# A hybrid decoder block on eight cores: weights in 1 MB pieces in four slots, wider casts, the next tile's v around the second norm's transposes, constants on ScalarE's queue

**Profile.** The page is one execution under the profiler, slowest core; times in us unless marked ns, Lnnn a source line. Parts: engine busy times, 40 slices in busy tenths (PEclk is TensorE's granted clock), DMA queues, the critical chain, the costliest instruction groups (busy, mean ns, idle before and its releaser), DMA issues.

```text
span 2876.8 us, 42628 instructions; the slowest of 8 cores (2865.8 to 2876.8 us)
## 1 busy us (share of the span) xinstructions
PE 2551.6 (89%) x14800; PEld 1398.7 (49%) x14800; DVE 1248.1 (43%) x2163; ACT 1319.4 (46%) x2623; POOL 239.3 (8%) x288
## 2 busy tenths in 40 slices
PE   3887705999999999999999899899999999999997
PEld 1443403555555555555555555555554555555553
DVE  3664401534534444444444354453453453444443
ACT  3764402545435435544544544455454454543542
POOL 2331012000100100100100100100100000010010
PEclk9998957999999999999999999999999999999999
DMA  8999999774564565556456457457556456456454
GB/s 172 160 184 149 205 106 160 211 226 152 174 211 163 177 199 178 176 184 211 159 184 227 141 193 228 149 167 237 162 172 224 155 176 225 154 171 211 147 174 150
DMA packets 195052, 518.15 MB, mean 180 GB/s; under 512 B 17697, under 2 KB 77163, under 8 KB 194852
## 3 DMA queue, kind: packets, MB, share of 16 engines
q1 hardware_dynamic: 125428, 445.45, 49.0%
q0 software_dynamic: 69424, 69.97, 15.8%
HBM read 536.56 MB, written 55.61 MB: 206 GB/s over the span
## 4 chain that ended last, share of the span: by engine, by line
PE 78%; issue 9%; ACT 6%; POOL 2%; DVE 2%; DMA 2%; SPq 0%; DVEq 0%; POOLq 0%; ACTq 0%
PE ps L381 41%; PE ps L401 29%; PE ps L423 2%; POOL wsc L1363 1%; ACT xn L981 1%; DVE xc L1273 1%; DMA px<-xp 1%; ACT pxn L851 1%; POOL xn L1402 1%; PE ps L553 1%; PE ps L674 1%; PE ps L675 1%; PE ps L432 0%; DMA wsl<-wsc 0%; DVE pcum L1142 0%
## 5 line engine op out<-in xcount | busy, mean ns | idle before, releaser
L381 PE MATMUL ps<-Fm,wsl 128*128 128x384 bf16 (+1 forms) x7392 | 1251.6, 330 | 15.2 <-DVE Fm L1104 9.3
L381 PEld LDWEIGHTS ps<-Fm,wsl 128*128 128x128 bf16 x7392 | 725.0, 98 | 528.3 <-issue 48.0
L401 PE MATMUL ps<-wsl,Fm 128*128 128x512 bf16 x2640 | 580.7, 379 | 2.1 <-POOL Fm L1400 1.7
L401 PEld LDWEIGHTS ps<-wsl,Fm 128*128 128x128 bf16 x2640 | 257.4, 98 | 302.2 <-issue 3.3
L1051 ACT ACTIVATE a_e<-ps,colv 128x384 f32<-128x384 f32 x242 | 160.9, 669 | 284.1 <-PE ps L381 283.4
L1320 DVE SCALAR_TENSOR_TENSOR a_e<-ps,colv,a_e 128x384 f32<-128x384 f32 x242 | 148.4, 613 | 251.0 <-ACT a_e L1051 250.9
L401 PE MATMUL ps<-wsl,sg 128*128 128x512 bf16 x1056 | 231.5, 379 | 1.6 <-issue 0.9
L423 PE MATMUL ps<-identb,xn 128*128 128x128 bf16 x792 | 65.3, 247 | 175.4 <-POOL xn L1394 110.0
L990 ACT ACTIVATE sg<-ps 128x384 bf16<-128x384 f32 x176 | 85.2, 491 | 283.8 <-PE ps L381 283.6
L401 PEld LDWEIGHTS ps<-wsl,sg 128*128 128x128 bf16 x1056 | 102.8, 98 | 123.7 <-issue 4.6
L1035 ACT ACTIVATE xn<-hb 128x512 bf16<-128x512 f32 x66 | 41.6, 630 | 245.4 <-DVE hb L1308 239.2
(11 more groups left out here) (159 smaller groups left out, 2597.1 us busy)
## 6 DMA issues: line engine op xcount, KB each, us to landing
wsl<-wsc SPq DMA_DIRECT2D x796, 512.0 KB, 3.6
y<-hb POOLq DMA_DIRECT2D x11, 1536.0 KB, 11.7
px<-xp SPq DMA_DIRECT2D x8, 2048.0 KB, 20.3
wsc<-w_in POOLq DMA_DIRECT2D x28, 512.0 KB, 49.1
hb<-xf POOLq DMA_DIRECT2D x9, 1536.0 KB, 11.2
wsc<-w_up POOLq DMA_DIRECT2D x22, 512.0 KB, 40.4
wsl<-wsc SPq DMA_DIRECT2D x22, 256.0 KB, 2.9
wsc<-w_down POOLq DMA_DIRECT2D x10, 512.0 KB, 62.6
```

The costliest lines, as they stand in the source:

```text
L381: ins = pe.matmul(psb[u.b][:, 0:TT], wp[:, k, jc * 128:(jc + 1) * 128], src[:, k, 0:TT], start=(k == 0), stop=(k == 7))
L401: ins = pe.matmul(psb[us[b].b][:, 0:512], src[:, b * 128:(b + 1) * 128], wp[:, kk, :], start=(kc == 0), stop=(last and kk == nk - 1))
```

**Timings so far.**

| | us |
|---|---|
| median of 3 runs | 2877.76 (2875.52 to 2878.67) |
| the profiled execution's own time | 2878.38 |
| its span, core 5 (first to last instruction) | 2876.8 |
| spans of the eight cores | 2865.8 to 2876.8 |
| granted share of TensorE's clock, by core | 0.959 to 0.964 |

**Task.**

```python
u = rms_norm(h, norm_mix_g)
q, k, v, r, a_lr, c_in, g_gla, g_conf = split(u @ w_in)
log_a = log_sigmoid(a_lr @ w_alpha_up + b_alpha) / 16
o = gla_chunked(q * 128 ** -0.5, k, v, log_a)      # S_t = diag(a_t) S_{t-1} + k_t^T v_t
br_gla = (rms_norm(o, gla_norm_g) * silu(r)) @ w_gla_o
c = layer_norm(causal_dwconv(c1 * sigmoid(c2), conf_dw_w))   # 31 taps
br_conf = silu(c) @ w_conf_o
h = h + (sigmoid(g_gla) * br_gla + sigmoid(g_conf) * br_conf) @ w_out
u = rms_norm(h, norm_ffn_g)
a, b = split(u @ w_up)                              # 2 x 2816 columns
h = h + (silu(causal_dwconv(a, ffn_dw_w)) * b) @ w_down
return rms_norm(h, final_norm_g)
```

**Modification.**

- Pieces are twice as wide: 512 columns x 8 row blocks, 1 MB, 39 of them; `NSLOT` = 4. A cast group has two pieces, and in the prefix one or two groups are issued for each prefix tile in place of one.
- The next tile's v is computed in the tile before: the first half between wo and tru2, the second between tru2 and ua. Its first half is evicted by VectorE (ahead of tru2's evictions), its second by ScalarE (behind them). For this the next tile's first norm and its transposes 'tru' move ahead of wo, and the rows lie in a buffer of their own, `Fu`. In tile 0 v follows alpha_proj.
- `r`, `c2`, `c1` and `v` fill one bank after the other (`as_blocks`) and not three at a time.
- 'alr' stays in SBUF (`pwa`). `xc` shares its place with `kTs` and `sTs`; squares of the attention go to `xn`. The conv evictions into `Fm[0]` wait for `u2_tail`.
- At the start, the first prefix tile comes in four loads with a semaphore each, the constants and the table are issued on ScalarE's queue, the conv weights are made inside the prefix, GpSimd no longer waits for `identb` and `negb` but for the second prefix tile, ScalarE waits for `negb` later, and the fourth slot is loaded only when the prefix's last rows are scaled.

```diff
-NSLOT = 5
+NSLOT = 4
...
-    cast_group = [0 if p < 3 else 1 + (p - 3) // 4 for p in range(NP)]
+    cast_group = [0 if p < 2 else 1 + (p - 2) // 2 for p in range(NP)]
...
+        names = [nm for nm in full_names[1:] if nm not in v_names]
+        at_v = names.index(('ua', 0))
+        return names[:at_v] + (v_names if ti + 1 < NFULL else []) + names[at_v:]
...
+            def as_blocks(tag, g, gg, wp, srcf, nb):
+                for b in range(nb):
+                    u = take(tag, g, gg, b)
+                    for kc in range(8):
+                        ins = pe.matmul(psb[u.b][:, 0:512], srcf[:, kc, b * 128:(b + 1) * 128], wp[:, kc, :],
+                                        start=(kc == 0), stop=(kc == 7))
+                    ins.then_inc(filled[u.b], 1)
+                piece_done(u)
...
+            def v_half(g, gg):
+                if gg == 0:
+                    for cp in range(4):
+                        wait_drained('tru', g, cp)
+
+                as_blocks('v', g, gg, piece(('v', gg)) if g else cur['v', gg], Fu, NB)
...
+                ws_chunks('go', g, range(8), Fm[1], TT, [('trog', g, cp) for cp in range(4)])
+                ws_chunks('co', g, range(8), Fm[0], TT, [('ctr', g, cp) for cp in range(4)])
+                if ti + 1 < NFULL:
+                    head_transposes(ti + 1)
...
+                    as_group(('wo', g, gg), gg, [('wo', gg)], mg_src, NB, [8])
+                if ti + 1 < NFULL:
+                    v_half(g + 1, 0)
+                transposes('tru2', g, NB, (xn_done, 2 * NB * ti + (3 if ti + 1 < NFULL else 2) * NB))
+                if ti + 1 < NFULL:
+                    v_half(g + 1, 1)
                 for i in range(11):
-                    wp = piece(('ua', i))
+                    if i % 2 == 0:
+                        wpa, wpb = piece(('ua', i // 2)), piece(('ub', i // 2))
...
-                if ti + 1 < NFULL:
-                    head_transposes(ti + 1)
...
+            act.wait_ge(rows_zero, 1)
+            for r_, nr, n_, src in vrows:
+                act.dma_start(out=vecs[r_:r_ + nr, 0, 0:n_], in_=src).then_inc(cst_in, 16)
+            act.dma_start(out=Tw[:, :], in_=tw_d[:, :]).then_inc(cst_in, 16)
+            act.wait_ge(id_in, 16)
             act.activation(out=identb[:, :], in_=identf[:, :], func=AF.Copy).then_inc(identb_done, 1)
-            act.wait_ge(negb_done, 1)
...
+                if ti:
+                    act.wait_ge(u2_tail, ti)
                 for cp in range(4):
                     u = U['ctr', g, cp]
...
+                if ti + 1 < NFULL:
+                    head_norm(ti + 1)
+                    evict_transposes('tru', g + 1, NB, R_G1, Fu)
+                    act.wait_ge(*full('tru', g + 1, 3))
...
                 evict_transposes('tru2', g, NB, R_G2, Fm[0])
                 if ti + 1 < NFULL:
-                    head_norm(ti + 1)
+                    v_evict(g + 1)
...
+                if more:
+                    evict_transposes('tru', g + 1, NB, R_G1, Fu)
                 for gg in range(2):
                     for b in range(NB):
                         u = U['wo', g, gg, b]
...
+                if more:
+                    v_evict(g + 1)
                 evict_transposes('tru2', g, NB, R_G2, Fm[0])
...
             cast(0)
-            pool.wait_ge(identb_done, 1)
-            pool.wait_ge(negb_done, 1)
+            pool.wait_ge(px_in[1], 16)
             cast(1)
             p_scale(0)
...
-                cast(i + 3)
-            for gi in range(NPT + 3, ncast):
+                for gi in range(3 + i + i // 2, 4 + i + (i + 1) // 2):
+                    cast(gi)
+            for gi in range(3 + NPT + NPT // 2, ncast):
                 cast(gi)
             pool.wait_ge(*prefix_over())
...
-            stream(4)
+            stream(NSLOT - 1)
+
+            sp.wait_ge(pxn_done, PB * (NPT - 1))
+            stream(NSLOT)
             sp.wait_ge(*prefix_over())
```

More of the change, by code:

```diff
@@ L151, in build_program @@
     NFULL = nfull_blocks // NB
-    v_names = [('v', g, kh) for g in range(2) for kh in range(2)]
+    v_names = [('v', g) for g in range(2)]
     def tile_names(ti):
[L156 to L160, removed]
+        names = [nm for nm in full_names[1:] if nm not in v_names]
+        at_v = names.index(('ua', 0))
+        return names[:at_v] + (v_names if ti + 1 < NFULL else []) + names[at_v:]
+    order = [pid[n] for n in v_names] + [pid[n] for ti in range(NFULL) for n in tile_names(ti)]
+    first_use = [p not in order[:i] for i, p in enumerate(order)]
     with ExitStack() as stack:
@@ L183, in build_program @@
         elast = sb("elast", [128, 4], F32)
-        wsl = [sb(f"wsl{i}", [128, 2048], BF16) for i in range(NSLOT)]
+        wsl = [sb(f"wsl{i}", [128, 4096], BF16) for i in range(NSLOT - 1)]
+        pwa = sb("pwa", [128, 8, 16], BF16)
         with ExitStack() as pre:
@@ L260, in build_program @@
         px_in = [sem(f"px_in{i}") for i in range(2)]
+        p0_in = [sem(f"p0_in{i}") for i in range(PB)]
+        id_in = sem("id_in")
         pxn_done = sem("pxn_done")
@@ L391, in as_group @@
                 us = [take(*tag, b, hold=True) for b in range(nb)]
-                kbase = 0
-                for pi, nm in enumerate(names):
+                kbase, nk_all = 0, sum(nks)
+                for nm, nk in zip(names, nks):
                     wp = piece(nm)
[L395 to L406, removed]
+                    for k0 in range(0, nk, 4):
+                        for b in range(nb):
+                            for kk in range(k0, min(k0 + 4, nk)):
+                                kc = kbase + kk
+                                src = srcf(kc, b)
+                                ins = pe.matmul(psb[us[b].b][:, 0:512], src[:, b * 128:(b + 1) * 128], wp[:, kk, :],
+                                                start=(kc == 0), stop=(kc == nk_all - 1))
+                            if kc == nk_all - 1:
+                                ins.then_inc(filled[us[b].b], 1)
+                    kbase += nk
+                    if kbase == nk_all:
+                        piece_done(us[-1])
                     else:
@@ L1186, in vector_program @@
                     p_gather(i - 1, 1)
+                else:
+                    for m in range(2):
+                        for n_ in range(2):
+                            u = U['wt', m, n_]
+                            dve.tensor_copy(WT[:, m, n_ * 512:(n_ + 1) * 512],
+                                            psb[u.b][0:MR, :])._wait_ge(*full('wt', m, n_)).then_inc(drained[u.b], 1)
                 p_decayed_k(i)
@@ L1210, in vector_program, with v_evict @@
                 base = NPT + 1 + ti * 3
+                more = 1 if ti + 1 < NFULL else 0
+                def v_evict(g):
+                    for b in range(NB):
+                        u = U['v', g, 0, b]
+                        dve.tensor_copy(vt[:, b, 0:512], psb[u.b][:, 0:512])._wait_ge(
+                            *full('v', g, 0, b)).then_inc(drained[u.b], 1)
                 if ti == 0:
                     scans(0, TT)
+                    v_evict(0)
                 k_evict(g, TT)
```

285 lines of the change are left out of this document (107 added, 178 removed).

**Estimate beforehand.** Bytes were taken to bound the kernel up to GpSimd's release, TensorE's waits and half clock elsewhere. 40 us up to tile 0's end plus 9 x 6.8 = 61 made 101 off 2878.4, on the median 2777 us; range 2745 to 2825.

**Effect.** Faster: a run takes 3.3% less time than it did.

The changed kernel takes 2778.45 us (median of 4 runs, 2777.04 to 2780.48) where the kernel before took 2876.64 in the same session (2872.81 to 2878.67): a ratio of 0.9668, with a 95% interval of 0.9655 to 0.968, or 98 us less.

A forecast was written before the change was run, and what follows sets the result against it.

The forecast's parts named there:

- v around the second norm: Between wo and ua in each later tile: v's matmuls cover idle time and the low clock, 6.8 us a tile saved.
- rival 2: Around the second norm: a new wait takes half of the gap's gain, 2811 us; chance 0.10.
- The release: GpSimd gets free of the weight casts at about 415 to 450 us, with 6 to 9 MB still to land.
- the bursts look counted in packets: GpSimd's queue of casts: bursts go by packet count whatever the bytes, so wider packets leave 6 to 9 MB at release.
- The end of tile 0: Tile 0's last projection ends at 582 us, near a floor of 576 us from bytes; 40 us gained.
- By bytes they move the same, so I take nothing: Weight casts: wide and narrow packets move about equal bytes, 317 and 307 bytes/ns, so no gain from cheaper wide casts.
- Rival 3: Weight casts: the wide ones are cheaper by the 14% of the busy share, 29 us saved, 2748 us; chance 0.08.
- The constants, "nothing, with that cover": At the start: moving them to ScalarE's queue gains nothing under the 110 us wait; without that cover up to 20 us.
- Four slots: Weight loads: a 1 MB piece lands in 7.2 us against 10.5 us of cover, so nothing in a steady tile.
- ScalarE's moved norm: The next tile's norm, some 7 us, moves behind the conv evictions and is hidden by all of go and co.
- Rivals 1, 4 and 5: 1: GpSimd released as late as before, 2807 us, chance 0.17; 5: no change, chance 0.02; Rival 4 has its own line.
- Rival 4: Up-projection: a pair takes two of four slots, so over 10.5 us of landing each pair waits, 2970 us; chance 0.05.

The follow-up runs named there:

- e2: The changed kernel with both halves of the next tile's v behind the second norm's transposes; 2848.44 us.
- e1: The changed kernel with each 512-column piece cast as two DMAs of 256 columns, 512-byte packets in place of 1024; 2821.5 us.
- e5: The changed kernel with the third block's attention rows of the first full tile scaled by ScalarE instead of GpSimd; ratio 0.9604 to the kernel before.
- e7: The changed kernel with the constants' DMAs back on SP's queue, ahead of the second prefix tile's load; 2791.2 us.
- e10: The changed kernel with the constants' DMAs back on SP's queue, behind the second prefix tile's load; 2782.6 us.
- e6: The changed kernel with one group of two casts after each prefix tile's scaling, in place of one and two by turns; fastest run 2784.1 us.
- e8: The changed kernel with three slots of 1 MB for weights in place of four; 2989.2 us.
- e11: The changed kernel with tile 0's up-projection weights cast straight into the slots and written from there to the buffer; 2768.13 us.
- e4: The changed kernel with the next tile's v at its old place, both halves behind q; 2851.99 us.
- e12: The changed kernel with only the second half of tile 0's up-projection weights cast straight into the slots; 2785.14 us.

**Why the prediction was right or wrong.**

- **The sum**: 2777 was forecast, 2778.45 measured, and the range held it. By the medians over the cores the term of 40 us for the start came as 34.7 and that of 61 for the nine tiles as 63, with 1.8 given back at the end. Several steps below these two terms missed, and that the total lies within 2 us is partly luck.
- **v around the second norm** (6.8 us a tile): right. The tiles are 7.0 us shorter by the medians. Of this 4.18 + 1.03 less 0.77 at L618 now, 4.4, is idle time, as forecast; 2.6 is left to the clock, forecast at 2.4, and e2 shows as much from the gap of 4.2 us alone. The cover held everywhere (rival 2 fell).
- **The release** (415 to 450 us, 6 to 9 MB left): too late and too little. It came at 370 to 388 us with 11.4 MB left on the profiled core. The step that failed is "the bursts look counted in packets": by packets left at the release, before, change and e1 have 6,125, 12,402 and 8,617, which is no constant. Nor is the number of casts: when one of its last bursts goes out, the changed kernel has 12 casts that have not landed, before 5 to 9 and e1 7. The wait ended 70 us earlier, not 5 to 40.
- **The end of tile 0** (582 us, near a floor of 576): 578.95. This step carried the forecast over the last one. The earlier release was handed back as 34.5 us of waits for weights, which I had not listed; e5 shows that the two make one sum (81.3 us of waits against 81.8). That the floor held although the release came 30 to 65 us earlier than forecast bears out the reasoning from bytes. That it was so near had luck in it, as two errors of opposite sign cancel: the first 40 us, counted as empty for 10, were empty for 4.4 (share 0.89), and the 180.6 MB moved at 314 bytes/ns in the rest, where 179 MB at 317 were counted.
- **"By bytes they move the same, so I take nothing"**: wrong, but by 2% only. On the profiled core the wide casts alone ran at 330 bytes/ns, at the bound that I had set for being wrong; over eight cores it is 324 against 318 before, and 319 to 321 against 314 on e1's chip. The Trainium skill ("DMA: Bandwidth & Descriptors", section "Why small descriptors are slow (HBM only)") ascribes a fixed overhead to each packet; my estimate from it was 8%. The runs agree in sign, at 2%. Rival 3's 14% was too much.
- **The constants, "nothing, with that cover"**: wrong. On SP's queue they cost 8 us ahead of the second load (e7), 4 to 5 behind it (e10). The 110 us do not hide them: the wait itself ends later when the casts start later.
- **Four slots, ScalarE's moved norm, the earlier casts**: nothing, as forecast; no wait for weights in a steady tile, 5.9 us to land, and e6.
- **Rivals 1, 4 and 5** did not come. Rival 4's mechanism is real: with one slot less every pair waits (e8).

What stays open: what limits GpSimd's queue of casts, whether the stretch is bound by what HBM or by what the DMA engines move (e11), and how the start's 35 us divide. e1 by packets gives 15 to 19, the constants 4 to 8, and v of tile 1 about 3 (e4 beside e2); the 5 to 13 that are left have no run of their own.

**What to carry to other kernels.**

When a queue's backlog and a wait lie in a stretch that is bound by bytes, work out the stretch's floor from bytes first: the wait can vanish and the time stay (e5), and a delay of the first transfers or of the first matmuls can reach the end although a large wait seems to hide it (8 us in e7, 4 to 5 in e10). Here a gap of 4 us in TensorE's work cost another 2.6 us of clock in each tile, so independent matmuls put around it gained more than the gap. Work moved into a byte-bound stretch brings its loads along (e4). Before counting on less traffic, see by which count it is less and when its transfers can start: e11 took 11 of 181 MB off by HBM's count, none by the queues', and gained 9 us.

**What the runs showed of the hardware.**

- GpSimd's casts are held in bursts: when packets write 512 bytes it issues about 4,000 packets at a time, then stands for 13 to 17 us (e1's last two); with 1024 bytes it issues two pieces of about 1024 packets and stands for 18 to 33 us (the changed kernel's last three). At the release 11.4 MB were left in the queue in the second case, 4.3 to 5.5 in the first.
- With all eight cores casting and loading at once the changed kernel moves 312 bytes/ns a core over 579 us; with casts alone 330 were reached on one core. The Trainium skill ("HBM Reference", section "Specifications (TRN2)") has about 358 GB/s for a core when both cores of a pair stream; these stretches reach 87 to 92% of that.
- Between two outputs the time is the same to 0.2 us on the four chips of e1 to e12 where v stands as in the changed kernel and there are four slots (218.3 to 218.5). The changed kernel's first output differs by 2.5 us between its two profiles (585.8 and 583.3).
